# Modulation of an encoder block: the first norm's part ahead of the input projections, the rest loaded and multiplied in their first sixteen slots

## The diff under test

Only shift and scale of the first norm (the first four blocks of 512 columns) are loaded and multiplied ahead of the projections. The products are turned round: w_ada is the stationary operand, silu(c) with its two columns the moving one, so that the values come out as columns, and rows, 2x2 products and the barrier are gone. w_ada is laid out on the host as twelve contiguous blocks, one transfer each. Behind w_in follow the other eight blocks; block 4+k is multiplied at the end of slot 2k+1. From slot 8 on, a block's buffer is that of the block four before. The second norm's scale is formed in slot 16, the gates are stored to DRAM from their columns at slot 18, the first three bias tables are loaded at slot 12, and part of the zero and one padding of `vaug` moves to slot 16, since the buffers lie there.

```diff
@@ buffers
-        wada_sb = [abf(64, [8, 1024]), abf(80, [8, 1024])]
+        wada_sb = [abf(o, [8, 512]) for o in (97, 105, 113.25, 121.25, 175.75, 183.75, 82.5, 191.75)]
-        psF = bank(6, 64)
+        psF = bank(4, 96)
...
@@ TensorE
+            def modulation(c):
+                w = wada_sb[c if c < 8 else c - 4]
+                pe.wait_ge(l_wada[c if c < 8 else c - 4], 16 if c < 8 else 32)
+                for e in range(4):
+                    col = (c // 2) * 16 + 2 * (4 * (c % 2) + e)
+                    for kc in range(8):
+                        ins = pe.matmul(psF[:, col:col + 2], lhsT=w[:, kc, e * 128:(e + 1) * 128],
+                                        rhs=scT[:, 2 * kc:2 * kc + 2], start=(kc == 0), stop=(kc == 7))
+                ins.then_inc(p_ada, 1)
+
+            pe.wait_ge(a_scT, 1)
+            for c in range(4):
+                modulation(c)
             pe.wait_ge(l_const, 16 * N_CONST)
-            pe.wait_ge(a_scT, 1)
-            pe.wait_ge(d_setup, 1)
-            for blk in range(6):
-                wb = wada_sb[blk % 2]
-                pe.wait_ge(l_wada[blk % 2], 128 * (blk // 2 + 1))
-                if blk > 0:
-                    pe.wait_ge(d_modrow, blk)
-                for half in range(2):
-                    for kc in range(8):
-                        ins = pe.matmul(bank(half)[0:2, :], lhsT=scT[:, 2 * kc:2 * kc + 2],
-                                        rhs=wb[:, kc, half * 512:(half + 1) * 512], start=(kc == 0), stop=(kc == 7))
-                ins.then_inc(p_ada, 1)
...
-            stage_barrier(pe, 1)
...
+                    if part == 0 and si < base[2] and si % 2 == 1:
+                        modulation(4 + si // 2)
@@ VectorE
+            dve.wait_ge(p_ada, 4)
+            dve.tensor_tensor(out=modF[:, 0:32], in0=psF[:, 0:32], in1=bfm[:, 0:32], op=ALU.add).then_inc(d_mod, 1)
+            dve.wait_ge(d_mod, 1)
+            shift_scale(0)
...
                     if si == base[2]:
+                        if part == 0:
+                            dve.wait_ge(p_ada, 12)
+                            dve.tensor_tensor(out=modF[:, 32:96], in0=psF[:, 32:96], in1=bfm[:, 32:96],
+                                              op=ALU.add).then_inc(d_mod, 1)
                         pad_q(0)
...
+                    if part == 0 and si == base[2]:
+                        dve.wait_ge(d_mod, 2)
+                        shift_scale(1)
@@ GpSimd
-            for blk in range(6):
-                if blk >= 2:
-                    pool.wait_ge(p_ada, blk - 1)
-                for kc in range(8):
-                    pool.dma_start(out=wada_sb[blk % 2][:, kc, :],
-                                   in_=wada_v[:, kc, blk * 1024:(blk + 1) * 1024]).then_inc(l_wada[blk % 2], 16)
+            def load_ada(c):
+                i = c if c < 8 else c - 4
+                if c >= 8:
+                    pool.wait_ge(p_ada, c - 3)
+                pool.dma_start(out=wada_sb[i], in_=wada_d[c]).then_inc(l_wada[i], 16)
...
+            for c in range(4):
+                load_ada(c)
             load_win()
-            pool.wait_ge(stage, 4)
...
+                for t in pre:
+                    normalise(t)
+                if part == 0:
+                    for c in range(4, 8):
+                        load_ada(c)
+                for si, sl in enumerate(slots):
+                    if part == 0 and si < base[2] and si % 2 == 0 and si >= 2 and si <= 8:
+                        load_ada(7 + si // 2)
                     if sl.norm is not None:
                         normalise(sl.norm)
+                    if part == 0 and si == base[2]:
+                        pool.wait_ge(p_ada, 12)
...
@@ SP
-            sp.wait_ge(d_modrow, 3)
-            sp.dma_start(out=gate_d[0], in_=modrow[2][0:2, :]).then_inc(st_gate, 16)
...
+                    if part == 0 and si == base[2] - 4:
+                        sp.wait_ge(p_ada, 9)
+                        load_tab(0)
+                        sp.wait_ge(p_ada, 10)
+                        load_tab(1)
+                        load_tab(2)
+                    if part == 0 and si == base[2] + 2:
+                        sp.wait_ge(d_mod, 2)
+                        for i in range(2):
+                            g = modF[:, 32 + 48 * i:48 + 48 * i].rearrange("p (k b) -> p k b", b=2)
+                            for b_ in range(2):
+                                sp.dma_start(out=gate_d[i][b_].rearrange("(k p) -> p k", p=128),
+                                             in_=g[:, :, b_], allow_slow_non_contiguous=True).then_inc(st_gate, 16)
```

More of the change, by code:

```diff
@@ L162, in static_tables @@
     bones[64:, 64:] = 1
-    return dict(ident=ident.astype(ml_dtypes.bfloat16), bones=bones.astype(ml_dtypes.bfloat16),
-                i2=np.eye(2, dtype=np.float32))
+    return dict(ident=ident.astype(ml_dtypes.bfloat16), bones=bones.astype(ml_dtypes.bfloat16))
 GROUPS = [[[0, 1], [2, 3, 4, 5], [6, 7, 8, 9], [10, 11, 12, 13], [14, 15]],
@@ L389, in build_nc @@
     cT_d = din("cT", [128, 16])
-    wada_d = din("w_ada", [D, 6 * D])
-    bada_d = din("b_ada2", [2, 6 * D])
+    wada_d = din("w_ada", [12, 128, 8, 512])
+    bada_d = din("b_ada2", [128, 96])
     ng_d = din("ng", [128, 16])
@@ L407, in build_nc @@
     bones_d = din("bones", [128, 128], BF16)
-    i2_d = din("i2", [2, 2])
     gate_d = [nc.dram_tensor("gate%d" % i, [2, D], F32, kind="Internal").ap() for i in range(2)]
     x1_d = [nc.dram_tensor("x1_%d" % i, [2048, D], F32, kind="Internal").ap() for i in range(2)]
-    wada_v = wada_d.rearrange("(kc p) e -> p kc e", p=128)
     win_v = win_d.rearrange("(kc p) e -> p kc e", p=128)
@@ L429, in build_nc @@
         bones = sb("bones", [128, 128], BF16)
-        i2 = sb("i2", [2, 2], F32)
         cT = sb("cT", [128, 16], F32)
@@ L439, in build_nc @@
         hbias = sb("hbias", [128, 16], F32)
-        modF = sb("modF", [128, 64], F32)
+        modF = sb("modF", [128, 96], F32)
         amod = sb("amod", [128, 32], F32)
@@ L465, in bank @@
             return ps[:, i * 512:i * 512 + n]
-        wada_sb = [abf(64, [8, 1024]), abf(80, [8, 1024])]
-        modrow = [af32(132.25 + 4 * i, [1024]) for i in range(6)]
-        brow = [af32(156.25 + 4 * i, [1024]) for i in range(6)]
-        psF = bank(6, 64)
+        wada_sb = [abf(o, [8, 512]) for o in (97, 105, 113.25, 121.25, 175.75, 183.75, 82.5, 191.75)]
+        psF = bank(4, 96)
+        bfm = af32(199.75, [96])
         hTg = [abf(0, [8, 640]), abf(10, [8, 512])]
@@ L511, in build_nc @@
         a2 = amod[:, 16:32].rearrange("p (k b) -> p k b", b=2)
-        sh2 = modF[:, 32:48].rearrange("p (k b) -> p k b", b=2)
+        sh2 = modF[:, 48:64].rearrange("p (k b) -> p k b", b=2)
         cw = convw[:, :].rearrange("p (c k) -> p c k", k=3)
@@ L525, in build_nc @@
         l_const = sem("l_const")
-        l_wada = [sem("l_wada0"), sem("l_wada1")]
-        l_brow = sem("l_brow")
+        l_cT = sem("l_cT")
+        l_wada = [sem("l_wada%d" % i) for i in range(8)]
         a_scT = sem("a_scT")
         p_ada = sem("p_ada")
-        p_fm = sem("p_fm")
         st_gate = sem("st_gate")
-        d_modrow = sem("d_modrow")
+        d_mod = sem("d_mod")
         d_setup = sem("d_setup")
@@ L609, in build_nc @@
         st_y = sem("st_y")
-        N_CONST = 11
+        N_CONST = 10
         x1_use = [[0] * 5, [4, 3, 3, 3, 3]]
@@ L621, in pe_program @@
             pe = nc.tensor
-            pe.wait_ge(l_const, 16 * N_CONST)
-            pe.wait_ge(a_scT, 1)
-            pe.wait_ge(d_setup, 1)
-            for blk in range(6):
-                wb = wada_sb[blk % 2]
-                pe.wait_ge(l_wada[blk % 2], 128 * (blk // 2 + 1))
-                if blk > 0:
-                    pe.wait_ge(d_modrow, blk)
-                for half in range(2):
-                    for kc in range(8):
-                        ins = pe.matmul(bank(half)[0:2, :], lhsT=scT[:, 2 * kc:2 * kc + 2],
-                                        rhs=wb[:, kc, half * 512:(half + 1) * 512], start=(kc == 0), stop=(kc == 7))
-                ins.then_inc(p_ada, 1)
-                if blk in (0, 1, 3, 4):
-                    pe.wait_ge(d_modrow, blk + 1)
-                    fb = (0, 1, 3, 4).index(blk)
-                    for kc in range(8):
[L639 to L642, removed]
-            stage_barrier(pe, 1)
+            def modulation(c):
[10 more added lines that the diff above has]
+                modulation(c)
+            pe.wait_ge(l_const, 16 * N_CONST)
             for part in range(2):
@@ L733, in outputs @@
                     if ch == 0:
+                        if part == 0 and bh == 0:
+                            pe.wait_ge(d_mod, 2)
                         if o_before(bh) is not None:
@@ L847, in pe_program @@
                 outputs(4 * last.head + 3)
-                stage_barrier(pe, 2 + 3 * part)
+                stage_barrier(pe, 1 + 3 * part)
                 o0 = before(NS, part)
@@ L884, in pe_program @@
```

(94 more changed lines are left out.)

## What the kernel has to compute

```python
mod = jnp.einsum('bd,de->be', jax.nn.silu(c), w_ada) + b_ada      # w_ada [1024, 6144], f32
sh1, sc1, g1, sh2, sc2, g2 = jnp.split(mod[:, None, :], 6, axis=-1)

h = rmsnorm(x, norm1_g) * (1 + sc1) + sh1
proj = jnp.einsum('btd,de->bte', h, w_in)                         # w_in [1024, 2048]
q, k, v, u = jnp.split(proj, ...)
a = neighborhood_attention(rmsnorm(q), rmsnorm(k), v, rpb)
p = multiscale_pool(u, w_pool, pool_scale)
x = x + g1 * (jnp.concatenate([a, p], axis=-1) @ w_out)

h = rmsnorm(x, norm2_g) * (1 + sc2) + sh2
gate, val = jnp.split(dwconv3(h @ w_up, conv_w, conv_b), 2, axis=-1)
return x + g2 * ((silu(gate) * val) @ w_down)
```

## The kernel as it stood

| | us |
|---|---|
| timed runs | 1910.81 and 1987.96 (median 1949.38) |
| profiled execution, its own time | 1910.31 |
| its span on the slowest core (core 6) | 1909.0 |
| spans of the eight cores | 1893.3 to 1909.0 |
| PE busy | 1624.1 (85%) |
| DVE busy | 1178.3 (62%) |
| ACT busy | 974.1 (51%) |
| POOL busy | 645.4 (34%) |

### Its profile

How to read it: one execution, slowest core, us unless ns; L and a number is a source line. 1 busy time by engine, 2 the same in 40 slices (tenths; PEclk the granted TensorE clock), 3 DMA queues, 4 the chain that set the end, 5 groups by cost and what they waited for, 6 DMA issues and landing times.

```text
span 1909.0 us, 37626 instructions; the slowest of 8 cores (1893.3 to 1909.0 us)
## 1 busy us (share of the span) xinstructions
PE 1624.1 (85%) x11283; PEld 1056.3 (55%) x11452; DVE 1178.3 (62%) x2548; ACT 974.1 (51%) x2058; POOL 645.4 (34%) x678
## 2 busy tenths in 40 slices
PE   3539988878689999999975898877869999999998
PEld 1215554434467777777743455543446777777774
DVE  0016786645467777777743578774547777777774
ACT  0016777655444444444424578764655444444442
POOL 3254210225343333333435321020735333333333
PEclk9659999869799999999986899996989999999998
DMA  9982223599991001011164123249999101101001
GB/s 127 161 202 86 97 90 98 129 219 247 214 150 46 34 35 45 24 45 46 31 159 151 67 93 116 98 111 217 243 228 160 45 26 43 45 24 45 35 35 45
DMA packets 100189, 196.16 MB, mean 103 GB/s; under 512 B 8838, under 2 KB 54022, under 8 KB 99736
## 3 DMA queue, kind: packets, MB, share of 16 engines
q0 software_dynamic: 64672, 60.04, 22.9%
q1 hardware_dynamic: 35320, 133.71, 20.5%
HBM read 220.18 MB, written 33.57 MB: 133 GB/s over the span
## 4 chain that ended last, share of the span: by engine, by line
PE 59%; DMA 14%; DVE 8%; issue 8%; ACT 6%; POOL 3%; SPq 1%; DVEq 0%; ACTq 0%; POOLq 0%
PE ps L899 27%; PE ps L915 14%; DMA x<-s_arena 7%; PE ps L689 5%; PE ps L673 4%; DMA s_arena<-w_down 3%; DMA s_arena<-w_ada 2%; DVE s_arena L1341 2%; PE ps L760 2%; ACT s_arena L985 2%; DVE ps L1208 2%; PE ps L744 1%; PE ps L632 1%; DVE s_arena L1321 1%; DVE s_arena L1145 1%
## 5 line engine op out<-in xcount | busy, mean ns | idle before, releaser
L899 PE MATMUL ps<-s_arena 128*128 128x258 bf16 x5632 | 680.2, 274 | 9.8 <-SPq L617 8.0
L899 PEld LDWEIGHTS ps<-s_arena 128*128 128x128 bf16 x5632 | 548.4, 98 | 157.5 <-issue 15.2
L1437 POOL TENSOR_TENSOR s_arena<-s_arena 128x256 bf16<-128x256 f32 x352 | 256.7, 730 | 601.4 <-ACT s_arena L1101 571.8
L1321 DVE SCALAR_TENSOR_TENSOR s_arena<-ps,s_convw,s_arena 128x256 f32<-128x256 f32 x704 | 336.7, 478 | 191.6 <-ACT s_arena L1089 188.8
L1089 ACT ACTIVATE s_arena<-ps,s_convb,s_convw 128x256 f32<-128x256 f32 x352 | 198.3, 563 | 475.3 <-PE ps L899 475.0
L1324 DVE SCALAR_TENSOR_TENSOR s_arena<-ps,s_convw,s_arena 128x256 f32<-128x256 f32 x704 | 340.3, 483 | 75.6 <-DVE s_arena L1321 2.8
L915 PE MATMUL ps<-s_arena 128*128 128x512 bf16 x1296 | 344.9, 384 | 31.0 <-DVE s_arena L1341 10.6
L915 PEld LDWEIGHTS ps<-s_arena 128*128 128x128 bf16 x1408 | 134.6, 98 | 140.2 <-issue 52.1
L1093 ACT ACTIVATE s_arena<-ps,s_convb,s_convw 128x256 f32<-128x256 f32 x352 | 195.7, 556 | 4.5 <-POOL s_arena L1437 4.3
L1376 POOL TENSOR_SCALAR s_arena<-s_arena,s_stat 128x1024 bf16<-128x1024 f32 x37 | 105.1, 2842 | 212.0 <-ACT s_stat L950 211.9
L985 ACT ACTIVATE s_arena<-ps 128x360 bf16<-128x360 f32 (+3 forms) x256 | 132.1, 526 | 84.0 <-DVE ps L1208 46.8
(11 more groups left out here) (91 smaller groups left out, 1595.2 us busy)
## 6 DMA issues: line engine op xcount, KB each, us to landing
s_arena<-rpbT SPq DMA_DIRECT2D x64, 640.0 KB, 4.7
s_arena<-w_up POOLq DMA_DIRECT2D x44, 512.0 KB, 40.7
s_arena<-xs SPq DMA_DIRECT2D x37, 512.0 KB, 5.1
s_arena<-xp SPq DMA_DIRECT2D x32, 512.0 KB, 9.0
x<-s_arena SPq DMA_DIRECT2D x32, 512.0 KB, 10.3
s_arena<-x SPq DMA_DIRECT2D x32, 512.0 KB, 3.2
s_arena<-w_ada POOLq DMA_DIRECT2D x48, 256.0 KB, 11.9
s_arena<-w_down POOLq DMA_DIRECT2D x44, 256.0 KB, 23.4
```

Of the source, the lines that this page charges most:

```text
L899: ins = pe.matmul(bank(2 * st_ + which)[:, 0:258], lhsT=wup2[j // 2][:, kc, which * 256 + j % 2 * 128: which * 256 + j % 2 * 128 + 128], r ...
L1321: dve.scalar_tensor_tensor(out=buf, in0=bank(2 * st_ + w)[:, 0:256], scalar=cw[:, ch, 0:1], in1=buf, op0=ALU.mult, op1=ALU.add).then_inc(d ...
L1437: pool.tensor_tensor(out=G[:, k % GSLOTS, :], in0=cv[st_], in1=sg[st_], op=ALU.mult).then_inc(g_G, 1)
```

## Forecast, written ahead of the run

Transfers were taken to bound the kernel until 142 us. Slots ending near 70 + 59 + 18 + 8 = 155 us instead of 201 give 46 us, 44 after the gate store: from 1910.8 to 1866 us, 8 in 10 between 1840 and 1898.

## On the chip

The kernel now needs 1.0% less time.

| | before | after |
|---|---|---|
| median, us | 1915.03 (26 runs) | 1895.7 (27 runs) |
| ratio after to before | | 0.9900, 95% interval 0.9884 to 0.9916 |
| profiled execution, span of the slowest core | 1909.0 | 1890.6 |
| PE busy in it | 1624.1 | 1597.1 |
| first weights of the output projection of part 0, us from the start | 409.8 | 394.5 |

The kernel became 1.0% faster, some 19 us, where 44 us were forecast. The projections came forward about as far as forecast, and then more than half of the lead was lost again within two slots.

What follows compares the result with a forecast made beforehand.

Steps and rivals of the forecast that it cites:

- The scattered store of the gates sits on the queue of the bias tables and may cost a few us: Gate store on the queue loading the bias tables: a few us lost, leaving 44 of the 46 us gained.
- Ahead of the projections the kernel is bound by transfers; with 8.4 MB taken out, slot 0 starts near 70 us, 72 us earlier: Before the projections: 12 MB remain to load, 60 to 70 us at 170 to 200 GB/s, starting some 5 us in.
- Sixteen slots take 59 us without the products: Projection slots 0 to 15: 59 us of TensorE work, read from a chain between 141.6 and 201.2 us.
- Eight products in the slots cost 18 us of TensorE: Deferred w_ada blocks in the slots: 32 matmuls each at 56 ns, about 1.8 us a block, 14 us, taken as 18.
- Odd slots wait for their blocks, 8 us in all: Projection slots: about 25 MB needs 125 to 145 us to land, so some odd slots wait, taken as 8 us.
- The slots end at 155 us: End of slot 15: 70 + 59 + 18 + 8 = 155 us instead of 201.
- Everything behind moves up by what the slots gained: All work after the projection slots: moves up by 46 us, 44 after the cost of the gate store.

## Afterwards

### Why the direction was right and the size was wrong

The main cause of the outcome: the change moved the seventeenth slot of the projections (slot 16, the first with a head of attention) forward by 48 us (a slot is one q or k product with one u or v product), and its new way of storing the gates gave some 20 to 29 us of that back. The gates now leave from columns, as four stores of 1024 pieces of 4 bytes each, and the bias tables that attention needs land late beside them. With the same 16 KB stored from the same place as 64 contiguous bytes per partition (the values then lie in another order; the work is the same), the kernel took 0.9762 of the time before (0.9715 to 0.9809) and not 0.9900 (0.9884 to 0.9916). The difference of the ratios, 0.0138 of 1915 us, is 26 us, give or take some 10 by the intervals. The two medians, 1876.0 and 1895.7 us, were not taken side by side and differ by 20 us; in the two traces slot 22, where the loss is over, differs by 29 us: 44 us of the lead were left there with the 64-byte pieces, 15 us with the 4-byte ones.

Point by point:

- *The scattered store of the gates sits on the queue of the bias tables and may cost a few us.* This is the step that failed. The risk was named and priced at 2 us (46 us of lead less 44); it cost some 20 to 29. The price was put on the store without a row for it: the kernel before stored two rows of 4 KB per gate, and no row of its trace has a store of 4-byte pieces. It was also thought of as a place in a queue. The trace shows more: the tables took 20.4 us to land instead of 4.6, TensorE stood still for 12.9 and 12.6 us between 181 and 217 us, and its granted clock was 0.73 and 0.66 in the two stretches from 175 to 225 us. With the stores on GpSimd's queue and the tables on SP's, the tables were waited for as long (31.3 us against 29.4) and the time stayed at 0.9877 (0.9828 to 0.9926), so the pieces hold up what both queues share.
- *Ahead of the projections the kernel is bound by transfers; with 8.4 MB taken out, slot 0 starts near 70 us, 72 us earlier.* The start is right: its first product is at 68.4 us. The 72 us are a misreading. The forecast took the row at 141.6 us for the start of slot 0, and that is slot 1; slot 0 of the kernel before has its first transposes at 121.9 us and its first product at 135.75, so it came 67.4 us earlier. The bytes were the larger cause and not the only one. A kernel that kept the new layout and the turned products but loaded all twelve blocks first had slot 0 at 125.05 us, after a wait of 30.4 us for w_in, and slot 16 at 189.7 instead of 152.9 us. The deferral is worth 36.7 us of the lead at slot 16, the new form of the modulation 11.4; the forecast put all of it down to the bytes.
- *Sixteen slots take 59 us without the products.* By the same misreading this is too short: from the first product of slot 0 to slot 16 the kernel before took 65.3 us.
- *Eight products in the slots cost 18 us of TensorE.* Too dear: 32 products took 0.78 us, 6.2 us for eight blocks at that pace. The forecast took the pace of products with 128 columns, 56 ns; with two columns a product took 24 ns.
- *Odd slots wait for their blocks, 8 us in all.* 11.6 us, all in slot 1; the other blocks were there in time.
- *The slots end at 155 us.* Slot 16 starts at 152.9, but in part by luck: 6 us too few for the slots and 4 too few for the wait stood against 12 too many for the products.
- *Everything behind moves up by what the slots gained.* It did, with the lead that was left: the output projection began 15.3 us earlier, the feed-forward network 15.8, and the span of the profiled execution is 18.4 us shorter. A further 2.8 us went between slots 16 and 19 (48.1 us of lead, then 45.3), where the second norm's scale is now formed and TensorE ran some products at half pace; this remained with the 64-byte pieces.

The Trainium skill, page "DMA: Bandwidth & Descriptors", section "Rules for kernel authors", says of a strided last dimension that it "Lowers to one descriptor per element. Rearrange so the last dim is contiguous instead". The trace agrees: it has 4240 packets under 512 bytes in the 46 us around the store, where the kernel before had 112 in the same slots. The same page of the Trainium skill, section "Issuing engines are not separate DMA queues", states that transfers of all issuing engines run on the same 16 DMA engines and interleave. The run with the stores on GpSimd's queue agrees in that another queue gave no shelter: a table took 36.1 us in the median to land beside the pieces.

What stays open: with the scattered stores taken apart, one every third slot, the kernel took 1901.26 and 1887.47 us, so they did not hide; the profile does not name what 17 us of VectorE's waits there were for. Whether the pieces cost their time in the DMA engines or in the memory behind them was not separated either.

### What to carry to other kernels

When work is moved off the start of a kernel, price the new way in which its results leave: here 16 KB in 4-byte pieces cost some 20 to 29 us, more than half of the 36.7 us that moving 8.4 MB of loads had won. Count the pieces of a store, not its bytes, and look at which transfers must land while it runs; putting it on another engine's queue did not take it out of their way here. A risk named in a forecast needs a size from a row; where no row has one, price it by what would stand still behind it, here two slots. And the first row of a chain of waits need not be the start of the work: look at the engine's rows in order of time.

### What the runs showed of the hardware

- Four stores from SBUF to DRAM, each of 1024 pieces of 4 bytes, took 25 to 32 us each to land from SP's queue and 29 to 42 us from GpSimd's. From 175 to 200 us, while they ran, the DMA share was 1.67 at 46 GB/s, so a high share of busy DMA engines said nothing about bytes moved. Two stores of 128 pieces of 64 bytes, the same bytes, landed in 5.8 us in the median.
- A table whose issue stood 0.5 us ahead of the stores on the queue (at 172.66 us) was late as well: VectorE got it at 192.57 us. Being first on the queue did not help the end of this transfer of 640 KB.
- TensorE took 32 products with weights of their own and two columns in 0.78 us, 24 ns each, at full granted clock; 128 columns took 56 ns.
